# Attention kernel: softmax weights left unscaled until after the value products

**Profile.** One profiled execution on the slowest core, in us unless ns is written; L12 is line 12 of the kernel. 1 busy time (PEld: TensorE's weight loads), 2 busy tenths in 40 slices (PEclk: granted clock), 3 DMA queues, 4 the chain that ended last, 5 costly groups with the idle time before them and its releaser, 6 DMA issues.

```text
span 185.3 us, 3016 instructions; the slowest of 8 cores (181.9 to 185.3 us)
## 1 busy us (share of the span) xinstructions
PE 170.0 (92%) x1175; PEld 125.3 (68%) x1175; DVE 95.8 (52%) x179; ACT 66.6 (36%) x136; POOL 50.2 (27%) x43
## 2 busy tenths in 40 slices
PE   5879979999999999996899999999998998998980
PEld 5769757576666886495798898778766784554420
DVE  0360233664553559999500056787788778325003
ACT  3141050433331158552140264349344352224120
POOL 4000605244123302999532231133331100000001
PEclk9995599999999999999999999999999999999998
DMA  5999999999999980799377492331723399997001
GB/s 90 232 300 306 328 330 317 328 289 318 320 334 330 322 282 7 170 312 311 120 173 226 123 234 99 113 104 36 283 91 113 105 272 286 342 307 282 0 0 58
DMA packets 14990, 39.81 MB, mean 215 GB/s; under 512 B 3072, under 2 KB 3456, under 8 KB 14976
## 3 DMA queue, kind: packets, MB, share of 16 engines
q1 hardware_dynamic: 14416, 38.79, 67.8%
q10 hardware_dynamic: 560, 0.84, 1.9%
HBM read 39.35 MB, written 0.26 MB: 214 GB/s over the span
## 4 chain that ended last, share of the span: by engine, by line
PE 38%; issue 26%; DVE 24%; DMA 6%; ACT 3%; POOL 1%; POOLq 0%; SPq 0%; DVEq 0%; ACTq 0%
PE bank L845 9%; PE bank L847 8%; PE bank L846 8%; DMA xT<-in_xT 6%; PE bank L873 4%; PE bank L896 3%; PE bank L1001 2%; DVE gacc L773 2%; DVE nk_lo L683 2%; DVE negm L788 2%; DVE k L639 1%; DVE t_swap L653 1%; DVE ff_c L762 1%; DVE q_bd L679 1%; DVE B L273 1%
## 5 line engine op out<-in xcount | busy, mean ns | idle before, releaser
L338 POOL TENSOR_TENSOR w_lo<-raw,w_hi 128x768 fp32r<-128x768 f32 (+2 forms) x24 | 38.0, 1589 | 59.4 <-ACT w_hi L384 59.3
L845 PE MATMUL bank<-h_hi,w_hi 128*128 128x512 f32 x64 | 26.7, 417 | 1.3 <-DVE h_lo L616 1.3
L847 PE MATMUL bank<-h_hi,w_lo 128*128 128x512 f32 x64 | 25.2, 393 | 0.0
L846 PE MATMUL bank<-h_lo,w_hi 128*128 128x512 f32 x64 | 25.1, 391 | 0.0
L845 PE MATMUL bank<-w_hi,h_hi 128*128 128x264 f32 (+1 forms) x64 | 22.8, 357 | 0.0
L846 PE MATMUL bank<-w_lo,h_hi 128*128 128x264 f32 (+1 forms) x64 | 21.6, 337 | 0.0
L847 PE MATMUL bank<-w_hi,h_lo 128*128 128x264 f32 (+1 forms) x64 | 21.6, 337 | 0.0
L384 ACT ACTIVATE w_hi<-raw 128x768 fp32r<-128x768 f32 (+2 forms) x24 | 16.4, 695 | 4.7 <-DMA raw<-in_w 4.1
L845 PEld LDWEIGHTS bank<-h_hi,w_hi 128*128 128x128 f32 x64 | 12.0, 188 | 6.3 <-issue 4.5
L397 ACT ACTIVATE h_hi<-xT,shift 128x512 fp32r<-128x512 f32 x8 | 5.8, 722 | 26.4 <-DVE xT L611 20.7
L964 PE MATMUL bank<-raw,h_own 128*64 128x512 f32 x64 | 15.0, 597 | 0.0
(11 more groups left out here) (182 smaller groups left out, 274.1 us busy)
## 6 DMA issues: line engine op xcount, KB each, us to landing
raw<-in_ada SPq DMA_DIRECT2D x16, 512.0 KB, 11.4
raw<-in_wq SPq DMA_DIRECT2D x8, 512.0 KB, 11.0
raw<-in_gate SPq DMA_DIRECT2D x8, 512.0 KB, 4.0
raw<-in_wz SPq DMA_DIRECT2D x8, 512.0 KB, 7.7
raw<-in_wo SPq DMA_DIRECT2D x8, 512.0 KB, 9.2
raw<-in_w SPq DMA_DIRECT2D x8, 384.0 KB, 10.5
raw<-in_w2nd SPq DMA_DIRECT2D x8, 260.0 KB, 7.6
raw<-in_fv SPq DMA_DIRECT2D x8, 256.0 KB, 5.8
```

What stands on the lines that cost most here:

```text
L338: pool.tensor_tensor(w_lo[:, s, 0:w], raw[:, UNIT[u] % NRAW, 0:w], w_hi[:, s, 0:w].bitcast(F32), ALU.subtract).then_inc(split_done, 1)
L845: pe.matmul(dst, l_hi, r_hi, start=start, stop=False)
L846: pe.matmul(dst, l_hi, r_lo, start=False, stop=False)
L847: return pe.matmul(dst, l_lo, r_hi, start=False, stop=stop)
```

**Timings so far.**

| | before |
|---|---|
| time, median of 3 runs (lowest to highest) | 187.3 us (186.78 to 188.19) |
| profiled execution: its time, span of its slowest core | 187.35 us, 185.3 us |
| spans of the eight cores | 181.9 to 185.3 us |
| TensorE busy (matmul) | 170.0 us, 92% |
| VectorE busy | 95.8 us, 52% |
| ScalarE busy | 66.6 us, 36% |
| GpSimd busy | 50.2 us, 27% |

**Computes.**

```python
def masked_softmax(logits, mask):
    m = max(logits); p = exp(logits - m)
    return p / max(sum(p), 1e-30)

# forgetting heads: logits = q k * scale + cum_q - cum_k
y_fox = (masked_softmax(logits) @ v) * silu(fz)
# native-sparse heads: three branches, mixed by gates per head and token
o_nsa = g0 * (pc @ vc) + g1 * (ps @ v_sel) + g2 * (pw @ v_win)
y_nsa = o_nsa * silu(nz)
y = concat(y_fox, y_nsa) @ w_out
out = x + gate * rms_norm(y, g_post)
```

**Patch.** The exponentials are transposed and multiplied by the values as they are. The row sums of all twelve instances are kept. The two branches of a native-sparse pair go to different halves of their bank and the compressed branch to a bank of its own, by products that are issued after the eighth instance; VectorE then scales and adds the three once (`mix_branches`). The forgetting rows are divided in the instruction that multiplies them by `sz`. The transposes of an instance wait for its exponentials and no longer for a scaling. Declarations of tiles, banks and semaphores are left out here.

```diff
@@ VectorE
-            def gated(src, c0, instances, pair):
-
-                n = NPAIR if pair == NPAIR else 2
-                dve.wait_ge(pv_done, instances)
-                dve.tensor_tensor(y[:, pair:pair + n, :].rearrange("p j e -> p (j e)"), src[:, c0:c0 + n * HD],
-                                  sz[:, pair * HD:(pair + n) * HD], ALU.mult).then_inc(y_done, 1)
+            y_nsa = y[:, NPAIR:2 * NPAIR, :].rearrange("p j e -> p (j e)")
+            def mix_branches():
+                dve.wait_ge(exp_done, N_NSA)
+                link(dve.reciprocal(rinv[:, 0:N_NSA], rowsum[:, 0:N_NSA]))
+                g = gates[:, :].rearrange("p (i b) -> p i b", b=3)[:, :, 1:3]
+                link(dve.tensor_tensor(rinv[:, 0:N_NSA].rearrange("p (i b) -> p i b", b=2),
+                                       rinv[:, 0:N_NSA].rearrange("p (i b) -> p i b", b=2), g, ALU.mult))
+                dve.wait_ge(pv_done, N_NSA)
+                for i in range(NPAIR):
+                    last = dve.tensor_scalar(y[:, NPAIR + i, :], ON_BANK[:, HD * i:HD * i + HD], rinv[:, 2 * i:2 * i + 1], None,
+                                             ALU.mult)
+                link(last)
+                for i in range(NPAIR):
+                    last = dve.scalar_tensor_tensor(y[:, NPAIR + i, :], ON_BANK[:, 256 + HD * i:256 + HD * i + HD],
+                                                    rinv[:, 2 * i + 1:2 * i + 2], y[:, NPAIR + i, :], ALU.mult, ALU.add)
+                link(last)
+                dve.wait_ge(cmp_ready, 1)
+                dve.tensor_tensor(y_nsa, y_nsa, C_BANK[:, 0:256], ALU.add).then_inc(y_mixed, 1)
+            def gated_nsa():
+                dve.wait_ge(y_mixed, 1)
+                dve.tensor_tensor(y_nsa, y_nsa, sz[:, 256:512], ALU.mult).then_inc(y_done, 1)
+            def gated_fox(half):
+                dve.wait_ge(exp_done, N_NSA + 2 * half + 2)
+                r = slice(N_NSA + 2 * half, N_NSA + 2 * half + 2)
+                link(dve.reciprocal(rinv[:, r], rowsum[:, r]))
+                dve.wait_ge(pv_done, N_NSA + 2 * half + 2)
+                for i in (2 * half, 2 * half + 1):
+                    last = dve.scalar_tensor_tensor(y[:, i, :], OF_BANK[half][:, HD * i:HD * i + HD],
+                                                    rinv[:, N_NSA + i:N_NSA + i + 1], sz[:, HD * i:HD * i + HD],
+                                                    ALU.mult, ALU.mult)
+                last.then_inc(y_done, 1)
...
                     dve.wait_ge(exp_done, s - 1)
                 dve.tensor_reduce(negm[:, s % 2:s % 2 + 1], S_BANK[s % 2][:, :], AX_X, ALU.max, negate=True)\
                    .then_inc(max_done, 1)
-                dve.wait_ge(exp_done, s + 1)
-                r = rinv[:, s % 2:s % 2 + 1]
-                link(dve.reciprocal(r, rowsum[:, s % 2:s % 2 + 1]))
-                if b is not None:
-                    link(dve.tensor_tensor(r, r, gates[:, 3 * i + 1 + b:3 * i + 2 + b], ALU.mult))
-                dve.tensor_scalar(prob[:, s % 2, :], prob[:, s % 2, :], r, None, ALU.mult).then_inc(p_ready, 1)
                 if s == 0:
...
                     link(dve.tensor_tensor(gg[:, :], G_BANK[:, :], rows[:, 0, :], ALU.add))
                     dve.tensor_tensor(gg[:, :], gg[:, :], rows[:, 1, :], ALU.mult).then_inc(gg_done, 1)
+                    mix_branches()
                 if s == N_NSA + 2:
                     dve.wait_ge(z_tanh, 1)
                     dve.scalar_tensor_tensor(sz[:, :], sz[:, :], 1.0, Z_BANK[:, :], ALU.add, ALU.mult).then_inc(sz_done, 1)
                     dve.wait_ge(sz_done, 1)
-                    gated(ON_BANK, 0, 2 * NPAIR, NPAIR)
+                    gated_nsa()
                 if s == NI - 1:
-                    gated(OF_BANK[0], 0, NI - 2, 0)
-            gated(OF_BANK[1], 2 * HD, NI, 2)
+                    gated_fox(0)
+            gated_fox(1)
@@ TensorE
             def transposes(s):
-                pe.wait_ge(p_ready, s + 1)
+                pe.wait_ge(exp_done, s + 1)
                 if s == 0:
...
                     pe.wait_ge(fv_act, 2)
                     pe.wait_ge(fv_dve, 2)
-                if b == 1:
-                    pe.wait_ge(pcT_copied, 1)
-                out = OF_BANK[i // 2] if b is None else ON_BANK
+                if s == N_NSA + 2:
+                    pe.wait_ge(y_mixed, 1)
+                out, o0 = (OF_BANK[i // 2], HD * i) if b is None else (ON_BANK, 256 * b + HD * i)
                 for kt in range(NT):
                     for h in range(2):
                         c0 = kt * P + HD * h
                         v0 = P * i + HD * h if b is None else KV_W * b + HD * h
-                        last = pe.matmul(out[HD * h:HD * h + HD, HD * i:HD * i + HD], pT[:, s % 2, c0:c0 + HD],
+                        last = pe.matmul(out[HD * h:HD * h + HD, o0:o0 + HD], pT[:, s % 2, c0:c0 + HD],
                                          (vf if b is None else vnf)[:, kt, v0:v0 + HD],
-                                         start=(kt == 0 and b != 1), stop=(kt == NT - 1 and b is None))
-                if b == 1:
+                                         start=(kt == 0), stop=(kt == NT - 1))
+                last.then_inc(pv_done, 1)
+
+            def compressed_products():
+
+                pe.wait_ge(pcT_copied, 1)
+                pe.wait_ge(vcz_done, NPAIR)
+                pe.wait_ge(fv_dve, 2)
+                for i in range(NPAIR):
                     for h in range(2):
-                        last = pe.matmul(out[HD * h:HD * h + HD, HD * i:HD * i + HD], pcT[:, HD * h:HD * h + HD],
-                                         vcz[:, i, h, :], start=False, stop=True)
-                last.then_inc(pv_done, 1)
+                        last = pe.matmul(C_BANK[HD * h:HD * h + HD, HD * i:HD * i + HD], pcT[:, HD * h:HD * h + HD],
+                                         vcz[:, i, h, :], start=True, stop=True)
+                last.then_inc(cmp_ready, 1)
...
                     values(s - 1)
                 if s == N_NSA:
+                    compressed_products()
                     z_part(0, 1)
```

More of the change, by code:

```diff
@@ L111, in core_program @@
         Q_BANK, NG_BANK, Z_BANK = bank[6], bank[7], bank[2]
-        S_BANK, PT_BANK, ON_BANK = bank[4:6], bank[6], bank[7]
+        S_BANK, PT_BANK, ON_BANK, C_BANK = bank[4:6], bank[6], bank[7], bank[3]
         OF_BANK, YT_BANK, G_BANK, OUT_BANK = (bank[0], bank[3]), bank[1], bank[1], bank[2]
@@ L155, in core_program @@
         negm = sb("negm", [P, 2])
-        rowsum = sb("rowsum", [P, 2])
-        rinv = sb("rinv", [P, 2])
+        rowsum = sb("rowsum", [P, NI])
+        rinv = sb("rinv", [P, NI])
         ssq = sb("ssq", [P, 2])
@@ L229, in core_program @@
             "sc_ready", "c_masked", "c_shift", "c_exp", "c_prob", "pcT_ready", "pcT_copied"))
-        s_ready, max_done, exp_done, p_ready, pt_ready, pt_copied, pv_done = (sem(n) for n in (
-            "s_ready", "max_done", "exp_done", "p_ready", "pt_ready", "pt_copied", "pv_done"))
+        s_ready, max_done, exp_done, pt_ready, pt_copied, pv_done = (sem(n) for n in (
+            "s_ready", "max_done", "exp_done", "pt_ready", "pt_copied", "pv_done"))
+        cmp_ready, y_mixed = sem("cmp_ready"), sem("y_mixed")
         gate_acc, g_ready, gg_done = sem("gate_acc"), sem("g_ready"), sem("gg_done")
@@ L517, in _ @@
                     act.activation(prob[:, s % 2, :], S_BANK[s % 2][:, :], ACT.Exp, bias=negm[:, s % 2:s % 2 + 1],
-                                   accum_out=rowsum[:, s % 2:s % 2 + 1]).then_inc(exp_done, 1)
+                                   accum_out=rowsum[:, s:s + 1]).then_inc(exp_done, 1)
                 if 18 + s < len(SPLIT):
```

**Predicted.** The prediction took TensorE to set the pace from 112 to 180 us, so only its waits for VectorE could be won: 187.3 - 1.6 = 185.7 us, 0.9% faster, with a range of 184.7 to 187.0 us.

**Effect.** Run time went down by 1.1%.

The kernel after takes 185.3 us (median of 4 runs, 184.91 to 185.86), the one before 187.45 us (4 runs, 186.78 to 188.19): ratio 0.9886, with a 95% interval of 0.9841 to 0.9932, or 2.15 us less. The profiled execution took 185.33 us, with a span of 183.3 us on its slowest core.

What follows compares the result with a forecast made beforehand.

Steps and rivals of the forecast that it cites:

- the change can win only what TensorE loses by waiting for VectorE: 112 to 180 us: TensorE almost never idle, its matmuls unchanged in number and shape, so only its waits can be won.
- TensorE sets the pace from 112 to 180 us: From 112 to 180 us TensorE was taken as the pacing engine, almost never idle.
- TensorE's three waits for VectorE vanish and give 1.6 us: Waits for scaled weights (0.38 and 0.57 us) and the late adaLN gate sum (0.64 us) should vanish: 1.6 us.
- the likeliest case, within 1%: Whole kernel: a time within 1% of the old one, chance 0.56; faster by over 1% had 0.37.
- the waits of 0.32 and 0.57 us ahead of the output projection stay: Waits for gated native-sparse rows (0.32 us) and before output projection (0.57 us) stay; their tanh and gating chain keeps its length.
- the new mixing of the branches falls where VectorE had waited for scores: VectorE's mixing, eleven small instructions, about 3 us, falls where VectorE had waited for scores.
- VectorE loses some 20 us by its wait for the exponentials and its scaling: End of maxima to end of scaling: 1.7 us of VectorE, twelve times, some 20 us; little of it on the path.

**Why the prediction was right, and what it missed.**

The main cause of the 2.15 us: before, TensorE stood three times waiting for a late VectorE, twice for scaled exponentials and once for the adaLN gate sum, because VectorE had fallen behind; the change ended VectorE's backlog, and the three waits are gone. The stretch from the first scores to the output projection fell from 59.08 to 56.94 us on every core, and nothing outside of it changed.

- That the change can win only what TensorE loses by waiting for VectorE: right. VectorE's busy time fell by 9.9 us of a span of 185, the kernel's by 2.15.
- That TensorE sets the pace from 112 to 180 us: not throughout. From 118.8 to 154.3 us VectorE's row maxima never waited for TensorE's scores; VectorE, with the exponentials that it waited for, fell behind, and from the fifth instance's transposes on TensorE waited for it.
- That TensorE's three waits for VectorE vanish and give 1.6 us: they vanished, but the term was mis-sized. It was read from the idle times in brackets in TensorE's rows (0.38 + 0.57 + 0.64 us). From start to start the same waits cost 0.61, 0.81 and 0.71 us, 2.13 in all. With that the sum would have been 187.3 - 2.1 = 185.2 us; the forecast was 185.7, the measured time 185.3. This also put the likeliest case, within 1%, on the wrong side of the bound: the time fell by 1.14%, though its interval of 0.7 to 1.6% doesn't settle that.
- That the waits of 0.32 and 0.57 us ahead of the output projection stay: right, they read 0.32 and 0.57 us after.
- That the new mixing of the branches falls where VectorE had waited for scores: right. It took 2.6 us (forecast: about 3), and no wait of TensorE follows it.
- That VectorE loses some 20 us by its wait for the exponentials and its scaling: right as a count, but not the whole reason for the backlog. It left out that five of VectorE's long instructions ran beside GpSimd's weight splits (subtractions that form the low parts of weights) and took 11.0 us instead of 5.7. In the old kernel this part was necessary: with the splits cut to an eighth of their columns, every wait and scaling still there, the time fell from 187.08 to 184.9 us and the stretch to 56.91 us. It was not enough by itself: with VectorE's gate sum halved instead, the lengthening stayed and the old kernel took 185.38 us.

The change took the waits and the scaling out and, unforeseen, shifted VectorE's order against GpSimd's, which undid most of the overlap as well. No run has the change with the overlap kept. An estimate from the trace after: VectorE waits 1.7 to 3.0 us for scores ahead of the maxima of the third to the eighth instance, and the overlap had cost it at most 1.1 us in any one instance, so the work taken out would probably have been enough alone.

The runs also say what the gain was not. Cutting the link between scaling and transposes won nothing by itself: with the transposes free of the scaling, but VectorE still waiting and scaling into an unused tile, the new kernel took 187.76 us against 187.2 before. Nor did the gain come by the instance: with only the native-sparse rows changed it took 185.04 us against 187.2, the whole gain. And removing the scaling was one of several ways, as the halved gate sum shows. Against a TensorE that never waited, VectorE was 2.13 us late by the gate sum, and single reliefs of more than that ended the waits (all but 0.17 us with the halved gate sum). What each of wait, scaling and overlap adds to the backlog by itself was not separated further.

**What to carry to other kernels.**

Work taken off an engine that is not the bottleneck is worth only the waits that it causes on the one that is; read those from start to start of the waiting engine's instructions against an undisturbed instance, since the idle times in brackets understated them here (1.59 against 2.13 us). When an engine is late, look for the same instruction with two lengths and for what runs beside the long ones, before taking work away: a busy time can hide a block. An order that ties two engines to the same releaser can make them collide each time, as in all six splits here, and moving a piece of work can shift the collision onto the path: with the gate sum moved ahead of the wait for the exponentials, the old kernel won only 0.5% (186.2 against 187.2 us), because the scaling now met the split and TensorE waited for it twice.

**What the runs showed of the hardware.**

VectorE and GpSimd held each other up. (A split is GpSimd's 128x512 subtraction, which forms the low part of a weight.) A 128x1024 gate sum of VectorE took 1.28 us alone and 2.31 us beside a GpSimd split, a 128x512 scaling 0.49 and 1.48 us; a split took 1.28 us alone and 1.47 us where VectorE's scaling ran when it began. It looks like waiting rather than sharing: the split at 120.91 us ended at 122.38, and the gate sum beside it, begun at 121.15, ended at 123.46, 1.08 us after the split. After the change a split that began during a gate sum took 1.82 us, and that gate sum its usual 1.25. In each of these cases the one that began second paid. Even a 128x4 scaling on VectorE took 1.14 us beside a split (0.17 us alone). The Trainium skill (SBUF — State Buffer, Who interferes with whom) says that VectorE and GpSimd share a pair of SBUF ports as an exclusive lock, which a VectorE instruction needs if it has two SBUF inputs or runs in a two-port mode, and that whichever issues first keeps the pair for the whole instruction; the lengths above agree.

The times of such blocked instructions count as busy in the profile: about 5 us of VectorE's 95.8 us before were this.
